# Key norm as the exponential's scale, inputs by converting DMA, gates on columns in a decoder layer on 8 cores

**Trace summary.** One profiled execution on the slowest core, in us unless ns is written; L12 is line 12 of the kernel. 1 busy time (PEld: TensorE's weight loads), 2 busy tenths in 40 slices (PEclk: granted clock), 3 DMA queues, 4 the chain that ended last, 5 costly groups with the idle time before them and its releaser, 6 DMA issues.

```text
span 2990.4 us, 42453 instructions; the slowest of 8 cores (2959.6 to 2990.4 us)
## 1 busy us (share of the span) xinstructions
PE 2497.4 (84%) x13176; PEld 1015.2 (34%) x13176; DVE 1382.2 (46%) x1447; ACT 1738.6 (58%) x2283; POOL 584.3 (20%) x310
## 2 busy tenths in 40 slices
PE   3899989999999999889789798898204797988996
PEld 1344434333333333333333333343001343433443
DVE  4553213444545444555555555554644444353532
ACT  2423265677677767777667667679533644645421
POOL 3561012233222233122221122110420000000000
PEclk9999999999999999999999999999657898999998
DMA  8741122323234343542431231211451234334353
GB/s 238 253 166 50 36 92 99 113 92 113 86 124 120 112 141 121 115 111 69 97 107 43 80 101 51 85 38 47 137 186 68 67 105 153 104 122 130 107 175 116
DMA packets 205716, 326.84 MB, mean 109 GB/s; under 512 B 68912, under 2 KB 109104, under 8 KB 204592
## 3 DMA queue, kind: packets, MB, share of 16 engines
q1 hardware_dynamic: 182432, 263.82, 28.4%
q0 software_dynamic: 4640, 34.08, 5.0%
q10 hardware_dynamic: 18432, 26.22, 2.4%
HBM read 279.50 MB, written 88.08 MB: 123 GB/s over the span
## 4 chain that ended last, share of the span: by engine, by line
PE 65%; DVE 12%; issue 8%; ACT 8%; DMA 3%; POOL 3%; SPq 1%; ACTq 0%; DVEq 0%; POOLq 0%
PE psall L763 12%; PE psall L817 8%; PE psall L742 7%; PE psall L808 7%; PE psall L1552 4%; PE psall L1527 4%; PE psall L674 4%; PE psall L1538 4%; PE psall L804 2%; ACT arena L969 2%; DVE arena L1172 2%; PE psall L797 2%; PE psall L681 2%; DMA arena<-xT 2%; PE psall L841 2%
## 5 line engine op out<-in xcount | busy, mean ns | idle before, releaser
L969 ACT ACTIVATE arena<-psall 128x1024 bf16<-128x1024 f32 x960 | 928.1, 1021 | 372.0 <-PE psall L742 369.4
L763 PE MATMUL psall<-arena 128*128 128x512 bf16 (+3 forms) x2112 | 547.2, 382 | 18.5 <-ACT arena L969 9.3
L742 PE MATMUL psall<-arena 64*128 64x512 bf16 (+3 forms) x2112 | 342.3, 385 | 41.3 <-ACT arena L969 30.3
L1355 POOL TENSOR_TENSOR arena<-arena 128x4096 bf16<-128x4096 f32 x30 | 210.6, 7020 | 497.6 <-DMA arena<-xT 497.6
L817 PE MATMUL psall<-arena 128*128 128x512 bf16 x960 | 247.6, 395 | 58.4 <-DVE arena L1287 45.5
L763 PEld LDWEIGHTS psall<-arena 128*128 128x128 bf16 x2112 | 194.8, 99 | 287.5 <-issue 97.0
L808 PE MATMUL psall<-arena 128*128 128x512 bf16 x960 | 243.9, 388 | 0.8 <-DVE arena L1232 0.6
L1362 POOL TENSOR_TENSOR arena<-arena 128x512 bf16<-128x512 f32 x60 | 88.1, 1491 | 678.1 <-ACT arena L1017 678.1
L1172 DVE TENSOR_TENSOR arena<-arena 128x512 bf16<-128x512 f32 x180 | 191.5, 1109 | 30.5 <-ACT arena L1017 30.5
L1527 PE MATMUL psall<-arena 128*128 128x512 bf16 x704 | 177.9, 398 | 29.4 <-DMA arena<-Wg_b 17.0
L1299 DVE TENSOR_TENSOR arena<-psall,arena 128x512 bf16<-128x512 f32 x120 | 83.0, 692 | 215.0 <-PE psall L817 215.0
(11 more groups left out here) (152 smaller groups left out, 3171.9 us busy)
## 6 DMA issues: line engine op xcount, KB each, us to landing
arena<-xT SPq DMA_DIRECT2D x42, 2048.0 KB, 12.3
R_s<-arena SPq DMA_DIRECT2D x56, 512.0 KB, 2.8
arena<-Wg_b SPq DMA_DIRECT2D x88, 256.0 KB, 2.8
arena<-Wu_b SPq DMA_DIRECT2D x88, 256.0 KB, 2.8
arena<-Wd_b SPq DMA_DIRECT2D x176, 128.0 KB, 2.2
arena<-DV_s SPq DMA_DIRECT2D x88, 192.0 KB, 3.0
DV_s<-arena ACTq DMA_DIRECT2D x48, 192.0 KB, 4.0
arena<-w SPq DMA_DIRECT2D x4, 2048.0 KB, 19.6
```

Source lines behind the costliest of these rows:

```text
L742: mm = e.matmul(S_ps[u % 2][:, 512 * hh + c0:512 * (hh + 1)], KX[s % 2][rows, hp, 128 * kt:128 * (kt + 1)], q, start=True, stop=(s >= 2))
L763: mm = e.matmul(O_ps[:, 512 * hh + c0:512 * (hh + 1)], VX[s % 2][:, kt, 2 * hp + hh, :], PT[u % 4][:, 512 * hh + c0:512 * (hh + 1)], start ...
L969: e.activation(out=PT[u % 4], in_=S_ps[u % 2], func=AF.Exp).then_inc(a_exp, 1)
L1355: e.tensor_tensor(out=XSQ, in0=XT, in1=XT, op=ALU.mult).then_inc(p_xsq, 1)
```

**Old kernel.**

| | before |
|---|---|
| median of 3 runs | 2988.7 us (2986.61 to 3001.45) |
| the profiled execution: time; span | 2991.92 us; 2990.4 us |
| busy: PE, DVE, ACT, POOL | 84%, 46%, 58%, 20% |
| exponentials of the foreign slots (ACT L969) | 928.1 us busy, 1021 ns each, x960 |
| values (PE L763), scores (PE L742), busy | 547.2 us, 342.3 us |
| transposes of the weights (PE L814) | 12.3 us busy, x120 |
| squares (POOL L1355) | 210.6 us busy, 7020 ns each, x30 |
| reads of x (xT), 2048 KB each | 12.3 us to landing, x42 |

**Computes.**

```python
h = rmsnorm(x, g_mix_pre[layer])          # x * rsqrt(mean(x*x) + eps) * g
proj = h @ w_in[layer]
fq, fk, fv, fgate, dq, dk, dv = jnp.split(proj, split_points, axis=-1)
log_f = jax.nn.log_sigmoid((fgate + b_f[layer]).astype(jnp.float32))
...
c = jnp.cumsum(log_f, axis=-1)
s = jnp.einsum('bhqd,bhkd->bhqk', qi, k).astype(jnp.float32) * scale
s = s + ci[..., :, None] - c[..., None, :]
s = jnp.where(key_pos[None, :] <= q_pos[:, None], s, -jnp.inf)
p = jax.nn.softmax(s, axis=-1)
return jnp.einsum('bhqk,bhkd->bhqd', p.astype(v.dtype), v)
```

**Patch.** The normalised copy of x is no longer made for the 30 key blocks. Instead x is read twice: as f32 for the squares, and by a DMA issued from GpSimd that converts it to bf16 straight into the matmul's input. Keys stay unnormalised; the reciprocal norm of each key, a column with keys on partitions, is the scale of the exponential. Values get it multiplied into their decay weight.

Gates and statistics share one bank (GS): sixteen matmuls with 32 columns each, in four strips of 32 rows. A copy and four f32 matmuls with a selecting matrix add the strips and turn them onto columns (T). The gate functions then act on 128 x 32 elements; sums over tokens come from a short scan over the tiles and three f32 matmuls (C). The square is issued in eight pieces, and the division of the dilated attention uses one wide exponential for two. The table of the schedule is changed for the new items. The projection weights of the gates get an array of their own, padded with zeros to 32 columns.

```diff
-        DS_AT = (0, 2, 5, 7, 10, 12, 15, 17, 20, 22, 25, 27)
+        DS_AT = (1, 3, 5, 7, 10, 13, 15, 17, 19, 22, 25, 27)
...
+        WEIGHT = {"GS": 4, "T": 2, "C": 1, "K": 1, "V": 1}
+        ALL, HEAD, REST, ONE = tuple(range(8)), (0, 1, 2, 3), (4, 5, 6, 7), (0,)
+
+        def block_items(b):
+            return ([("GS", b, 0, ONE), ("K", b, 0, ALL), ("K", b, 1, HEAD), ("T", b, 0, ONE), ("K", b, 1, REST),
+                     ("K", b, 2, ALL), ("K", b, 3, HEAD), ("C", b, 0, ONE), ("K", b, 3, REST)]
+                    + [("V", b, i, ALL) for i in range(4)])
...
+        per_free = [("GS",), (("K", 0),), ("T", ("K", 1)), (("K", 2),), ("C", ("K", 3)), (),
+                    (("V", 0),), (("V", 1),), (("V", 2),), (("V", 3),)]
...
-                if k == "St":
-                    if first:
-                        e.wait_ge(p_xsq, b + 1)
-                    mm = e.matmul(bank, ONESB, XSQ[:, kc, :], start=first, stop=last)
...
-                    mm = e.matmul(bank[0:8, :], WKV[:, kc, 1024:1032], HT[b % 2][:, kc, :], start=first, stop=last)
...
+                if k == "GS":
+                    e.wait_ge(d_h[b % 2], 16 * (b // 2 + 1))
+                    e.wait_ge(p_xsq, b + 1)
+                    for kc in range(8):
+                        r = kc % 4
+                        e.matmul(bank[32 * r:32 * r + 32, :], WG[:, kc, :], HT[b % 2][:, kc, :], start=(kc < 4), stop=False)
+                    for kc in range(8):
+                        r = kc % 4
+                        mm = e.matmul(bank[32 * r:32 * r + 32, :], ONE8, XSQ[:, kc, :], start=False, stop=(kc >= 4))
+                    mm.then_inc(t_gs, 1)
+                elif k == "T":
...
+                    e.wait_ge(v_gs, b + 1)
+                    for j in range(4):
+                        mm = e.matmul(bank[:, 16 * j:16 * j + 9], GSB[:, 128 * j:128 * (j + 1)], SELG, start=True, stop=True)
+                    mm.then_inc(t_t, 1)
+                elif k == "C":
+                    e.wait_ge(v_ip, b + 1)
+                    e.matmul(bank[:, 32:40], ONESF, IP.rearrange("p (h t) -> p h t", t=4)[:, :, 3], start=True, stop=True)
+                    e.matmul(bank[:, 0:32], ONESF, IP, start=True, stop=False)
+                    e.matmul(bank[:, 0:32], TRIM, GSP, start=False, stop=True).then_inc(t_c, 1)
...
-                    e.activation(out=PT[u % 4], in_=S_ps[u % 2], func=AF.Exp).then_inc(a_exp, 1)
+                    if u == slot_start[s]:
+                        e.wait_ge(a_rc, 2 * (s - 1))
+                    e.activation(out=PT[u % 4], in_=S_ps[u % 2], func=AF.Exp, scale=RC[s % 2][:, kt:kt + 1]).then_inc(a_exp, 1)
...
-                for kc in kcs:
-                    ins = e.tensor_tensor(out=HT[b % 2][:, kc, :], in0=XT[:, kc, :], in1=RSTD, op=ALU.mult)
...
-                e.tensor_tensor(out=XSQ, in0=XT, in1=XT, op=ALU.mult).then_inc(p_xsq, 1)
...
+                for k0 in range(0, 8, 1):
+                    ins = e.tensor_tensor(out=XSQ[:, k0:k0 + 1, :], in0=XT[:, k0:k0 + 1, :], in1=XT[:, k0:k0 + 1, :], op=ALU.mult)
+                ins.then_inc(p_xsq, 1)
...
+            def inputs(b):
                 if b >= 2:
                     e.wait_ge(t_v, 4 * (b - 1))
...
+                e.dma_start(out=HT[b % 2], in_=xT_v[:, :, 512 * (NOWN + b):512 * (NOWN + b + 1)]).then_inc(d_h[b % 2], 16)
```

More of the change, by code:

```diff
@@ L163, in build_program, with by_tile @@
         HT = [ar.alloc(8 * 512, BF16).rearrange("p (k n) -> p k n", n=512) for _ in range(2)]
-        RSTD = ar.alloc(512, F32)
-        ROW1 = ar.alloc(512, F32)
+        GSB = ar.alloc(512, F32)
+        FC = ar.alloc(512, F32)
+        TSB = ar.alloc(36, F32).rearrange("p (t c) -> p t c", c=9)
         QS = [ar.alloc(CH, BF16) for _ in range(2)]
         WCOL = [ar.alloc(32, F32).rearrange("p (t h) -> p t h", h=8) for _ in range(2)]
-        GSP, GE = ROW1[0:8, :], ROW1[32:40, :]
-        CS, WROW = ROW1[0:8, :], ROW1[64:72, :]
+        TRIM, ONESF, SELG, BFB = FC[:, 0:128], FC[:, 128:256], FC[:, 256:265], FC[:, 272:280]
+        NT = [FC[:, 280 + 8 * i:288 + 8 * i] for i in range(2)]
+        RC = [FC[:, 296 + 8 * i:304 + 8 * i] for i in range(2)]
+        LNC = FC[:, 312:316]
+        GZ, GSP, IP, ZC = (FC[:, 320 + 32 * i:352 + 32 * i] for i in range(4))
+        WR = [FC[:, 448 + 32 * i:480 + 32 * i].rearrange("p (t h) -> p t h", h=8) for i in range(2)]
+        def by_tile(a):
+            return a.rearrange("p (h t) -> p t h", t=4)
         S_ps = [PSALL[:, 0:1024], PSALL[:, 1024:2048]]
@@ L252, in build_program @@
         d_vr = [sem(f"d_vr{i}") for i in range(2)]
[L254 to L257, removed]
+        d_x, p_xsq, d_cst = sem("d_x"), sem("p_xsq"), sem("d_cst")
+        d_h = [sem(f"d_h{i}") for i in range(2)]
+        t_gs, v_gs, t_t, v_ts, a_ln, a_rc, v_gz, a_ge, a_gsp, v_ip = (
+            sem("t_gs"), sem("v_gs"), sem("t_t"), sem("v_ts"), sem("a_ln"), sem("a_rc"), sem("v_gz"), sem("a_ge"), sem("a_gsp"), sem("v_ip"))
+        t_c, v_nt, v_z, a_w, v_w = sem("t_c"), sem("v_nt"), sem("v_z"), sem("a_w"), sem("v_w")
         t_k, v_k, t_v, v_v, p_vf = sem("t_k"), sem("v_k"), sem("t_v"), sem("v_v"), sem("p_vf")
@@ new lines, in build_program, with numbered @@
+        ALL, HEAD, REST, ONE = tuple(range(8)), (0, 1, 2, 3), (4, 5, 6, 7), (0,)
[3 more added lines that the diff above has]
+                    + [("V", b, i, ALL) for i in range(4)])
+        pr_bank, pr_before, last_in = {}, {}, [None, None]
+        def numbered(k, b, i, bank):
+            pr_bank[k, b, i] = bank
+            for n in (0, 1) if k == "DS" else (bank,):
+                pr_before[(k, b, i), n] = last_in[n]
+                last_in[n] = (k, b, i)
@@ new lines, in build_program @@
+        for s in range(1, DIL_SLOT):
+            seq = block_items(2 * s - 2) + block_items(2 * s - 1)
+            total, n, bank = sum(WEIGHT[k] * len(kcs) for k, _, _, kcs in seq), 0, 0
+            for k, b, i, kcs in seq:
+                if kcs[0] == 0:
+                    bank = 1 - bank
+                    numbered(k, b, i, bank)
+                if k in ("T", "C"):
+                    bank = 1 - bank
+                for kc in kcs:
+                    c = slot_first[s] + n * slot_cycles[s] // total
+                    mm_at.setdefault(c, []).append((k, b, i, kc))
+                    n += WEIGHT[k]
+                    if k not in ("K", "V") or kc == 7:
+                        done_at[k, b, i] = c
@@ L406, in build_program @@
+        free_cycles = [o for o in range(32) if o not in DS_AT]
+        per_free = [("GS",), (("K", 0),), ("T", ("K", 1)), (("K", 2),), ("C", ("K", 3)), (),
+                    (("V", 0),), (("V", 1),), (("V", 2),), (("V", 3),)]
+        do_at = {}
+        for j, o in enumerate(DS_AT):
+            o += 2
+            while o in DS_AT or o in do_at:
+                o += 1
+            do_at[o] = j
         ds_at = {}
@@ L420, in build_program @@
                     ds_at[c] = key
-                    numbered(*key)
+                    numbered(*key, 0)
                     done_at[key] = c
                     continue
[L424 to L428, removed]
+                todo = []
+                if s < 1 + NSLOT:
+                    n = free_cycles.index(o)
+                    b = 2 * (s - 1) + n // 10
+                    todo += [(it, b, 0) if it in ("GS", "T", "C") else (it[0], b, it[1]) for it in per_free[n % 10]]
+                if o in do_at:
+                    todo.append(("DO", m, do_at[o]))
                 for k, b, i in todo:
-                    numbered(k, b, i)
-                    mm_at.setdefault(c, []).extend((k, b, i, kc) for kc in range(1 if k in ("W", "DO") else 8))
+                    bank = 1 - bank
+                    numbered(k, b, i, bank)
+                    mm_at.setdefault(c, []).extend((k, b, i, kc) for kc in range(8 if k in ("K", "V") else 1))
                     done_at[k, b, i] = c
-            assert not seq
         items_at = {}
@@ L616, in dil_store @@
                 e.dma_start(out=OT_s[m], in_=OTD).then_inc(d_otd, 16)
-            inputs(0)
+            e.dma_start(out=FC[:, 0:288], in_=cst_d).then_inc(d_cst, 16)
+            e.dma_start(out=XT, in_=xT_v[:, :, 512 * NOWN:512 * (NOWN + 1)]).then_inc(d_x, 16)
             for c in range(NCYC + 6):
-                for k, b, i in items_at.get(c - 5, ()):
-                    if k == "St" and b + 1 < NB:
+                for k, b, i in items_at.get(c, ()):
+                    if k == "GS" and b + 1 < NB:
                         inputs(b + 1)
@@ L765, in values, with bank_free @@
                 mm.then_inc(t_pv, 1)
-            def bank_free(n):
-                if n < 2:
+            def bank_free(item, bank):
+                if pr_before[item, bank] is None:
                     return
-                k, b, i = item_of[n - 2]
+                k, b, i = pr_before[item, bank]
                 if k == "DS":
@@ L810, in project @@
                         mm.then_inc(t_k, 1)
```

(98 more changed lines are left out.)

194 lines of the change are left out of this document (81 added, 113 removed).

**Forecast.** The prediction took TensorE, busy 84 to 94%, to bound the kernel between 500 and 2000 us. Shorter TensorE work 57, waits gone 50, less 10 for the chain: about 97 us off 2988.7, giving 2892 us, range 2840 to 2945.

**Outcome.** Faster: a run takes 5.7% less time than it did.

The kernel after takes 2828.27 us (median of 4 runs; before 2995.07 us in the same set), a ratio of 0.9434 with a 95% interval of 0.9385 to 0.9484: 167 us faster, where 97 were forecast.

What follows compares the result with a forecast made beforehand.

Steps and rivals of the forecast that it cites:

- Half of TensorE's waits behind VectorE go: TensorE waits about 100 us behind VectorE's normalising and stretched operations; half of that was counted as gone, 50 us.
- TensorE's own work: Statistics, gates and small transposes, about 137 us, give way to overlapping strips (27 us) and f32 matmuls (50 us), gaining 57.
- The second read of x stays hidden: An added converting read of 2 MB per block, requested some 40 us ahead, should be hidden; an f32 read takes 12.3 us.
- The longer chain from sums to value weights gives back 10 us: More hand-overs between the sums and the value weights may give back 10 us of the gain.
- Evacuations queue behind normalising, and operations stretch beside the square: Given reason for TensorE's waits behind VectorE: queued evacuations, and operations beside GpSimd's 7 us square (division 2509 ns against 1.21 us).

**Why the prediction was wrong.**

The direction was right, the size was not: 97 us forecast, 167 measured (2828 us, below the range of 2840 to 2945). The main cause of the gain is that TensorE no longer waits behind VectorE, 112.7 us of waits before and 4.1 after, nor runs at half clock after such waits. Three holds on VectorE made most of these waits. Undone alone in the old kernel, they gave 74 us (the normalising left out and its result replaced by a converting DMA), 30 us (the two divisions of the dilated attention put behind the evacuations, with one wide exponential for two) and 16 us (the long square in eight pieces). With all three undone the kernel took 2867 us instead of 2990, 123 us of the gain, and 23.2 us of the waits were left.

**Half of TensorE's waits behind VectorE go, 50 us: the step that failed.** The forecast took 100 us of waits and counted half as gone, without a reason for the half. 108.6 of 112.7 us went, and two things were left out of the sum.

First, a wait costs more than its length. The timeline of the kernel before shows two holds in one (start and duration in us; in brackets the idle time before):

```profile
1558.63 7.01 POOL L1355 TENSOR_TENSOR arena<-arena 128x4096 bf16<-128x4096 f32 x1 [10.82 <-DMA arena<-xT]
...
1560.23 1.22 DVE L1222 TENSOR_TENSOR arena<-arena,psall 128x1024 f32<-128x1024 f32 x1 [0.17 <-PE psall L763]
...
1561.37 5.35 DVE L1259 TENSOR_TENSOR arena<-arena 64x1024 bf16<-64x1024 f32 x1
...
1566.65 1.21 DVE L1232 TENSOR_TENSOR arena<-psall,arena 128x1024 f32<-128x1024 f32 x1
...
1568.21 3.57 PE L804 MATMUL psall<-arena 128*8 128x512 bf16 x8 [4.95 <-DVE arena L1232]
...
1571.72 1.89 PE L763 MATMUL psall<-arena 128*128 128x512 bf16 x4
...
1574.33 1.04 PE L763 MATMUL psall<-arena 128*128 128x512 bf16 x4
...
1574.94 1.22 DVE L1259 TENSOR_TENSOR arena<-arena 64x1024 bf16<-64x1024 f32 x1 [7.09 <-ACT arena L1013]
```

GpSimd squares for 7 us. The division (L1259) starts beside it and lasts 5.35 us, until the square's end and its own 1.1 us more. The dilated bias (L1232) stands behind it, and eight gate matmuls wait 4.95 us for the bank. After that idle time TensorE runs slow: the eight take 3.57 us, and the next four value matmuls 1.89 us; the following four take 1.04. Of the twelve groups of eight gate matmuls in one piece in the dilated slots, the eight that waited 0.8 us or not at all took 1.89 us each, and the four that waited 3.17 to 6.92 us took 2.88 to 3.57. With the square in eight pieces no such group waited over 1.7 us, and all took 1.89. The same trace in short windows gives the granted clock:

```profile
1568.00:1571.00 3.00, 2.79 (x7) 0.88 (x8) 0.00 (x0) 0.00 (x0) 0.00 (x0) 0.50 0.00 0
1571.00:1573.00 2.00, 2.00 (x6) 0.43 (x4) 0.00 (x0) 1.04 (x2) 0.00 (x0) 0.50 0.00 0
1574.00:1577.00 3.00, 1.88 (x16) 0.71 (x12) 2.02 (x2) 2.95 (x4) 0.00 (x0) 1.00 0.00 0
```

The granted clock, the third number from the end, reads 0.50, 0.50 and 1.00, that is 1.2 GHz and then 2.4. The wait of 4.95 us cost (3.57 - 1.89) + (1.89 - 1.04) = 2.5 us more. In the sum, the granted clock was 0.95 to 0.98 in the foreign slots before and 1.00 after, and the same K, V and value matmuls took 1038.7 us before and 1015.0 after, 23.7 us less that the forecast did not count.

The stretched division stands beside an operation that was not stretched. The Trainium skill (SBUF — State Buffer, "SBUF: two separate sides") says that GpSimd and a VectorE operation with two SBUF inputs lock each other out of a shared port pair for the whole instruction. By that rule the division, with both inputs in SBUF, would wait and a sum with one input in PSUM would not. The trace agrees: beside the same square the division took 5.35 us, and the sum into the accumulator (L1222) before it 1.22.

The normalising held VectorE in the same manner. In the plain slots of the kernel before:

```profile
906.09 2.94 POOL L1362 TENSOR_TENSOR arena<-arena 128x512 bf16<-128x512 f32 x2 [16.41 <-ACT arena L1017]
906.12 3.45 DVE L1172 TENSOR_TENSOR arena<-arena 128x512 bf16<-128x512 f32 x2 [1.67 <-ACT arena L1017]
...
909.50 0.68 DVE L1287 CAST arena<-psall 128x512 bf16<-128x512 f32 x1
...
910.32 0.59 PE L817 MATMUL psall<-arena 128*128 128x512 bf16 x2 [2.96 <-DVE arena L1287]
...
912.86 2.23 PE L817 MATMUL psall<-arena 128*128 128x512 bf16 x5
...
916.42 1.25 PE L817 MATMUL psall<-arena 128*128 128x512 bf16 x5
```

Two multiplies stand beside GpSimd's two and take 3.45 us, the copy of K (L1287) waits behind them, and the first V matmul waits 2.96 us for that copy's bank. Five V matmuls soon after take 2.23 us, the next five 1.25.

Second, VectorE stood idle at the division for ScalarE's last exponential, 42.5 us in 7 waits of up to 7.1 us, with the bias of the next scores behind it in order. The row at 1574.94 is one of them. The forecast saw only the division's length. With the divisions put later alone, the eight slots with dilated attention went from 892.4 to 851.2 us in the profiled executions.

**TensorE's own work: 57 us forecast, 36 measured.** The statistics and gate matmuls were to become sixteen in four strips that overlap, with a few f32 matmuls behind them. The mechanism was right, the new work was priced too low. The sixteen took 36.9 us (27 forecast), 1.05 us per block, and so do overlap: eight gate matmuls took 1.89 us before, 236 ns each, not the 229 of the forecast. The f32 matmuls took 63.3 us (50 forecast).

**The exponential with a column of norms as scale was not priced.** It takes 1113 ns, and 1024 with a constant; with that constant in the new kernel, which leaves the norm out of the scores, it took 2802.5 us instead of 2827.1. So some 25 us of the gain were given back here. The Trainium skill (ScalarE: Activation LUTs, "What ACT_TABLE_LOAD costs") says that each one-per-partition pointer operand adds about 93 ns to the instruction. This case's 89 ns agrees, and by that figure 960 exponentials add an estimated 89 us of ScalarE.

**The second read of x stays hidden: right.** The converting DMA lands in 16.1 us, requested a block ahead, and TensorE never waits for it.

**The longer chain from sums to value weights gives back 10 us: not seen.** No wait of TensorE in the foreign slots names a step of the chain. Whether its steps on ScalarE delay the exponentials was not tested.

**Evacuations queue behind normalising, and operations stretch beside the square: right, but load as such is not the cost.** With 185 us of filler put on VectorE in the new kernel, nearly the 191.5 that the normalising took, it took 2846 us, 19 more. In the old kernel's timelines time is lost where long work has evacuations behind it. Why the filler is cheap was not settled: nothing waits for it, its pieces are shorter, GpSimd multiplies less beside it, and the order of the items is another.

By medians the 163 us from 2990.1 to 2827.1 are 123.4 from the three holds, 30.9 from TensorE's shorter work, and 33.3 from the new order of the items and gates on columns together (not parted; this term is the remainder), less 24.6 for the scale column. The 30.9 is below the 36 above because the gate matmuls were already back at full clock with the three holds undone.

TensorE's rows give nearly the same sum in another way. Waits behind VectorE fell by 109 us, K, V and value matmuls by 24 and statistics and gates by 36; waits for exponentials rose by 11 and score matmuls by 10. Together that is 148 of the 159 us by which the foreign slots became shorter.

**What to carry to other kernels.**

Where the busiest engine waits behind a lightly loaded one (VectorE was 46% busy here), look for what stands in its order at each wait: a long multiply, an operation that waits for a third engine, or one that stretches beside GpSimd. Price such a wait with the slower matmuls that follow it in the timeline. And when a constant operand becomes a column, measure the instruction: 89 ns times 960 reached the end with some 25 us although that engine was idle before them.

**What the runs showed of the hardware.**

- Sixteen matmuls with 32 columns of weights and 512 of data took 1.05 us changing the strip at each, and 1.08 us with four in a row in the same strip: the order made no difference to the kernel's time.
- The 64x1024 f32 division took 2509 ns on average in the kernel with 7 us squares, 1401 there when placed later, 1423 with the square in eight pieces, and 1215 in the kernel after.
- After TensorE had waited 3.17 to 6.92 us, eight 128x8 matmuls with 512 columns took 2.88 to 3.57 us instead of 1.89, with a granted clock of 0.50 where it was read.
- Four f32 matmuls with 128x128 weights and 9 columns (eight recorded) took about 1.0 us per block, much the same as sixteen bf16 strips of 512 columns.
